# Two sample state-update products as row halves of the TensorE array, from keys and values kept twice

## What was changed

`Ktm` becomes 128 x 128: rows 0 to 63 hold the masked first 128 keys' half, rows 64 to 127 the masked second half. `vS` holds the 64 sample values twice, in rows 0 to 63 and 64 to 127. The two update products of a sample follow one another directly, each with 64 rows of stationary and moving data, from rows 0 to 63 and 64 to 127, into banks of their own; no projections stand between them. The second copy of the values comes from 16 further projection matmuls a head, which write the PSUM rows 64 to 127 of the bank. The second half of the keys is brought to the lower rows by a second multiply on VectorE into `ktT` and a transpose of 128 columns. The zero padding falls away. The mask constant is kept twice. The plans of banks and semaphores follow (`plan_sample`, `WO0`; not shown). At the points where two products stood apart, VectorE's evictions of a sample stand together as well.

```diff
...
@@ -318,7 +320,7 @@
         kt.append(at("kt%d" % i, o + 8704, (9, 256), BF16))
     vv = several("vv", R3 + 4352, 8, (512,), BF16) + several("vv8", R4 + 29696, 4, (512,), BF16)
     vS = several("vS", R4 + 13312, 2, (512,), BF16)
-    Ktm = several("Ktm", R4 + 15360, 2, (256,), BF16)
+    Ktm = several("Ktm", R4 + 15360, 2, (128,), BF16)
     AT = several("AT", R4 + 33792, 2, (128,), BF16)
     ATS = at("ATS", R4 + 34304, (64,), BF16)
     tA = several("tA", R3 + 12544, 2, (384,), F32)
...
@@ -1087,18 +1083,19 @@
                 e.wait_ge(*kt_ok.at(("k", h, u)))
                 free(e, key)
                 for j in range(3):
-                    w = 64 if t == 2 and j == 2 else 128
-                    ins = e.transpose(out=tbank[0][0:w, j * 128:(j + 1) * 128], in_=ktT[u % 2][:, j * 128:j * 128 + w],
+                    ins = e.transpose(out=tbank[0][:, j * 128:(j + 1) * 128], in_=ktT[u % 2][:, j * 128:(j + 1) * 128],
                                       identity=ident_b)
                 ins.then_inc(pj.sem, 1)
             elif kind == "v":
                 tb = key[2]
-                T = rows(tb)
                 if i == 0:
                     if tb == 0:
                         e.wait_ge(*ld_w[slot_of[("v", h)]].at(("v", h)))
                     free(e, key)
-                ins = e.matmul(fbank[B.of[key]][0:T, :], lhsT=hT[:, i, tb * 128:tb * 128 + T], rhs=slot(("v", h))[:, i, :],
+                if tb == 8:
+                    e.matmul(fbank[B.of[key]][0:64, :], lhsT=hT[:, i, 1024:1088], rhs=slot(("v", h))[:, i, :], start=(i == 0), stop=(i == 15))
+                first, T = (64, 64) if tb == 8 else (0, 128)
+                ins = e.matmul(fbank[B.of[key]][first:128, :], lhsT=hT[:, i, tb * 128:tb * 128 + T], rhs=slot(("v", h))[:, i, :],
                                start=(i == 0), stop=(i == 15))
                 if i == 15:
                     ins.then_inc(pj.sem, 1)
...
@@ -1144,22 +1141,22 @@
                                rhs=ATS[0:64, :], start=True, stop=True)
             ins.then_inc(mm.sem, 1)
 
-        def sample(h, s, dc):
-            if dc == 0:
-                if s == 0:
-                    e.wait_ge(*on_ok.at(("intra", h)))
-                    if h == 0:
-                        e.wait_ge(*pad_z.end())
-                e.wait_ge(*s0_bf.at(h * 16 + s))
-                for b in range(4):
-                    for d in range(2):
-                        ins = e.matmul(bankOS[:, b * 64 + 4 * s:b * 64 + 4 * s + 4], lhsT=S0b[s % 2][:, d, b * 128:(b + 1) * 128],
-                                       rhs=qdT[h % 2][:, d, 1024 + 4 * s:1028 + 4 * s], start=(d == 0), stop=(d == 1))
-                ins.then_inc(mm.sem, 1)
-                e.wait_ge(*ktm_ok.at((h, s)))
-            key = ("su", h, s, dc)
-            free(e, key)
-            group(e, key, pbank[B.of[key]], [(Ktm[s % 2][:, dc * 128:(dc + 1) * 128], vS[h % 2])])
+        def sample(h, s):
+            if s == 0:
+                e.wait_ge(*on_ok.at(("intra", h)))
+            e.wait_ge(*s0_bf.at(h * 16 + s))
+            for b in range(4):
+                for d in range(2):
+                    ins = e.matmul(bankOS[:, b * 64 + 4 * s:b * 64 + 4 * s + 4], lhsT=S0b[s % 2][:, d, b * 128:(b + 1) * 128],
+                                   rhs=qdT[h % 2][:, d, 1024 + 4 * s:1028 + 4 * s], start=(d == 0), stop=(d == 1))
+            ins.then_inc(mm.sem, 1)
+            e.wait_ge(*ktm_ok.at((h, s)))
+            for dc in range(2):
+                free(e, ("su", h, s, dc))
+            for dc in range(2):
+                half = slice(64 * dc, 64 * dc + 64)
+                e.matmul(pbank[B.of[("su", h, s, dc)]], lhsT=Ktm[s % 2][half, :], rhs=vS[h % 2][half, :],
+                         start=True, stop=True).then_inc(mm.sem, 1)
 
         def upd(h, tb, dc):
             key = ("u", h, tb, dc)
...
@@ -1212,15 +1209,12 @@
                 fill(1)
                 upd(h, tb, 1)
                 fill(2)
-                sample(h, ss[0], 0)
+                sample(h, ss[0])
                 fill(3)
-                sample(h, ss[0], 1)
                 fill(4)
                 if len(ss) > 1:
-                    sample(h, ss[1], 0)
+                    sample(h, ss[1])
                 fill(5)
-                if len(ss) > 1:
-                    sample(h, ss[1], 1)
                 on_t(h, tb)
                 fill(6)
                 fill(7)
...
@@ -1626,10 +1621,10 @@
                     e.activation(out=kt[h % 2][:, 3 * t:3 * t + 3, cols], in_=src, func=AF.Copy).then_inc(pja.sem, 1)
                 else:
                     e.activation(out=kt[h % 2][:, 6:8, cols], in_=src[:, 0:2, :], func=AF.Copy)
-                    e.activation(out=kt[h % 2][0:64, 8, cols], in_=src[0:64, 2, :], func=AF.Copy).then_inc(pja.sem, 1)
+                    half = slice(64 * dc, 64 * dc + 64)
+                    e.activation(out=kt[h % 2][half, 8, 0:128], in_=src[half, 2, :], func=AF.Copy).then_inc(pja.sem, 1)
             elif kind == "v" and key[2] % 2 == 0:
                 tb = key[2]
-                T = rows(tb)
                 e.wait_ge(*pj.at(key))
                 i = 8 * h + tb - 12
                 if tb == 8:
...
@@ -1637,8 +1632,8 @@
                         e.wait_ge(*mm.at(("su", h - 2, 15, 1)))
                 elif i >= 0:
                     e.wait_ge(*mm.at(("u", i // 8, i % 8, 1)))
-                dst = vring(h, tb) if tb < 8 else vS[h % 2][0:64, :]
-                e.activation(out=dst, in_=fbank[B.of[key]][0:T, :], func=AF.Copy).then_inc(pja.sem, 1)
+                dst = vring(h, tb) if tb < 8 else vS[h % 2]
+                e.activation(out=dst, in_=fbank[B.of[key]], func=AF.Copy).then_inc(pja.sem, 1)
             elif kind == "g":
                 _, h, c, t = key
                 c0, n = TQ[t]
...
@@ -2101,6 +2096,8 @@
                 i = h * 6 + u - 2
                 if i >= 0:
                     e.wait_ge(*pj.at(("tr", i // 6, i % 6)))
+                if t == 2:
+                    e.tensor_tensor(out=ktT[u % 2][:, 320:384], in0=fbank[B.of[key]][:, 256:320], in1=tA[u % 2][:, 256:320], op=ALU.mult)
                 e.tensor_tensor(out=ktT[u % 2][:, 0:n], in0=fbank[B.of[key]][:, 0:n], in1=tA[u % 2][:, 0:n],
                                 op=ALU.mult).then_inc(kt_ok.sem, 1)
             elif kind == "v" and key[2] % 2:
...
@@ -2233,17 +2230,15 @@
                 on_(h, tb)
                 ev(2)
                 sample(h, ss[0], 0)
+                sample(h, ss[0], 1)
                 scans()
                 ev(3)
-                sample(h, ss[0], 1)
-                scans()
                 ev(4)
                 if len(ss) > 1:
                     sample(h, ss[1], 0)
+                    sample(h, ss[1], 1)
                 scans()
                 ev(5)
-                if len(ss) > 1:
-                    sample(h, ss[1], 1)
                 on_t(h, tb)
                 scans()
                 ev(6)
...
@@ -2527,7 +2522,7 @@
                 e.wait_ge(*mm.at(("su", n // 16, n % 16, 1)))
             i = h * 16 + s
             e.wait_ge(*pja.at(("tr", h, 5)))
-            e.tensor_scalar(out=Ktm[s % 2][0:64, :], in0=kt[h % 2][0:64, 8, :], scalar1=cst[0:64, K_RM + s:K_RM + s + 1],
+            e.tensor_scalar(out=Ktm[s % 2], in0=kt[h % 2][:, 8, 0:128], scalar1=cst[:, K_RM + s:K_RM + s + 1],
                             scalar2=None, op0=ALU.mult).then_inc(ktm_ok.sem, 1)
             e.wait_ge(*s0_ld[i % 4].at(i))
             if i >= 2:
...
@@ -2551,10 +2546,6 @@
             load(key)
         e.wait_ge(*ld_c.end())
         e.wait_ge(*mm.at(("S", 3, 1)))
-        for i in range(2):
-            e.memset(vS[i][64:128, :], 0.0).then_inc(pad_z.sem, 1)
-            e.memset(Ktm[i][64:128, :], 0.0).then_inc(pad_z.sem, 1)
-        e.wait_ge(*pad_z.end())
         for h in range(4):
             for s in range(16):
                 masked_keys(h, s)
...
@@ -2753,7 +2744,7 @@
     c[:64, K_TRIUS:K_TRIUS + 64] = np.where(same & (js > is_), -1.0 / 16, 0.0)
     c[:64, K_MASKS:K_MASKS + 64] = np.where(same & (js <= is_), 1.0, 0.0)
     rm = (np.arange(64)[:, None] // 4) == np.arange(16)[None, :]
-    c[:64, K_RM:K_RM + 16] = rm
+    c[:, K_RM:K_RM + 16] = np.tile(rm, (2, 1))
     c[:64, K_SEL:K_SEL + 16] = rm * (-1.0 / 16)
     c[:, K_LAST:K_LAST + 2] = -1.0 / 16
     c[:, K_ONESM:K_ONESM + 128] = 1.0 / 2048
...
```

More of the change, by code:

```diff
@@ L102 @@
 for _n in range(8):
-    WO0 += [("su", 3, 12 + _n // 2, _n % 2), ("wo", 0, _n // 2, _n % 2)]
+    if _n % 2 == 0:
+        WO0 += [("su", 3, 12 + _n // 2, 0), ("su", 3, 12 + _n // 2, 1)]
+    WO0.append(("wo", 0, _n // 2, _n % 2))
     if _n == 6:
@@ L425, in build_program @@
     ktm_ok = Tally(nc, "s_pool_ktm")
-    pad_z = Tally(nc, "s_pool_pad_zero")
     mk_ok = Tally(nc, "s_dve_reset_masks")
@@ L615, in plan_stream, with plan_sample @@
             proj_bank(key, pja)
-    def plan_sample(h, s, dc):
-        if dc == 0:
-            mm.plan(("inter", h, s))
```

(27 more changed lines are left out.)

## The program it belongs to

```python
# per head; k_tail, v: the sample's 4 tokens; s: (256, 512)
o_inter = q_dec @ s
s_new   = exp(b_last)[:, None] * s + k_tail.T @ v
```

## Where the time went without the edit

| what | value |
|---|---|
| time, median of 3 runs | 2654.89 us (2651.4 to 3135.23) |
| profiled execution, span of the slowest core | 2650.2 us (cores 2642.6 to 2650.2) |
| granted TensorE clock, mean of a core | 0.992 to 0.994 |
| TensorE busy | 2556.7 us, 96% |
| VectorE, ScalarE, GpSimd busy | 1098.8, 651.5, 246.6 us |
| of the slice 375 to 510 us: TensorE, VectorE, ScalarE, GpSimd busy | 130.10, 77.07, 55.19, 45.93 us |
| `su` products, `Ktm` operations | 128 and 64 |
| waits of TensorE from 240 to 800 us, by what ended them | S0b (GpSimd) 6.8, S0q (VectorE) 6.5, S_all (VectorE) 5.0, oT (VectorE) 2.5, S0z (VectorE) 2.0, S0p (VectorE) 1.4 us |

### One profiled run, no edit

The page is one execution under the profiler, slowest core; times in us unless marked ns, Lnnn a source line. Parts: engine busy times, 40 slices in busy tenths (PEclk is TensorE's granted clock), DMA queues, the critical chain, the costliest instruction groups (busy, mean ns, idle before and its releaser), DMA issues.

```text
span 2650.2 us, 46044 instructions; the slowest of 8 cores (2642.6 to 2650.2 us)
## 1 busy us (share of the span) xinstructions
PE 2556.7 (96%) x17276; PEld 1287.7 (49%) x17276; DVE 1098.8 (41%) x1798; ACT 651.5 (25%) x1262; POOL 246.6 (9%) x260
## 2 busy tenths in 40 slices
PE   5899999999989999999999999999999999999998
PEld 2445555555544445555544444544444444444443
DVE  5544174746431012122143431554627364453726
ACT  4553153433621001112177000501010101001013
POOL 1000133333220000000000000000000000000000
PEclk9999999999999999999999999999999999999999
DMA  9297389787865567887744764666445553545443
GB/s 220 57 203 123 70 197 197 195 196 191 183 174 78 82 79 148 166 154 137 163 64 84 140 127 64 88 103 86 67 65 69 84 71 64 70 75 79 64 64 135
DMA packets 225946, 309.91 MB, mean 117 GB/s; under 512 B 9796, under 2 KB 169284, under 8 KB 220964
## 3 DMA queue, kind: packets, MB, share of 16 engines
q0 software_dynamic: 161808, 163.65, 44.5%
q1 hardware_dynamic: 63923, 143.32, 17.8%
HBM read 399.03 MB, written 48.74 MB: 169 GB/s over the span
## 4 chain that ended last, share of the span: by engine, by line
PE 90%; ACT 3%; DVE 2%; DMA 2%; issue 2%; SPq 0%; DVEq 0%; ACTq 0%; POOL 0%; POOLq 0%
PE bank L903 69%; PE bank L1113 3%; PE tbank L1113 2%; PE tbank L1101 2%; PE bank L1101 2%; PE bank L1282 2%; PE bank L1080 2%; PE tbank L1080 2%; PE bank L1379 1%; DMA m_x<-x_main 1%; PE bankOS L903 1%; DMA p_x<-x_pre 1%; PE bank L1315 1%; PE bank L1313 0%; DMA S0z<-sg_in 0%
## 5 line engine op out<-in xcount | busy, mean ns | idle before, releaser
L903 PE MATMUL bank<-hfT,wslot 128*128 128x512 bf16 (+1 forms) x3072 | 473.8, 317 | 0.0
L903 PE MATMUL bank<-hT,wslot 128*128 128x512 bf16 (+1 forms) x2368 | 434.2, 345 | 0.0
L903 PE MATMUL bank<-wslot,fT 128*128 128x512 bf16 x1920 | 422.0, 379 | 0.0
L2411 DVE TENSOR_TENSOR x<-bank,x 128x512 f32<-128x512 f32 x480 | 330.3, 691 | 92.4 <-DVE x L2411 51.1
L903 PEld LDWEIGHTS bank<-hfT,wslot 128*128 128x128 bf16 x3072 | 230.5, 98 | 243.9 <-issue 2.9
L903 PEld LDWEIGHTS bank<-hT,wslot 128*128 128x128 bf16 x2368 | 201.9, 98 | 224.7 <-issue 2.8
L903 PEld LDWEIGHTS bank<-wslot,fT 128*128 128x128 bf16 x1920 | 186.6, 98 | 226.2 <-issue 3.3
L1863 ACT ACTIVATE xs<-bank 128x512 f32<-128x512 f32 (+1 forms) x192 | 84.2, 471 | 797.4 <-PE bank L903 796.2
L2399 DVE SCALAR_TENSOR_TENSOR fT<-bank,xs 128x512 bf16<-128x512 f32 (+1 forms) x192 | 97.0, 532 | 373.6 <-ACT xs L1863 373.5
L2522 POOL DMA_DIRECT2D wslot<-w_in x74 | 71.4, 968 | 790.4 <-PE bank L1315 305.1
L903 PE MATMUL bank<-oT,wslot 128*128 128x512 bf16 (+1 forms) x768 | 119.9, 317 | 2.5 <-DVE oT L2165 2.5
(11 more groups left out here) (294 smaller groups left out, 2828.3 us busy)
## 6 DMA issues: line engine op xcount, KB each, us to landing
wslot<-w_ff POOLq DMA_DIRECT2D x31, 2048.0 KB, 19.8
wslot<-w_in POOLq DMA_DIRECT2D x14, 2048.0 KB, 22.0
u<-ub SPq DMA_DIRECT2D x256, 100.0 KB, 4.8
wslot<-w_in POOLq DMA_DIRECT2D x44, 512.0 KB, 9.9
wslot<-w_in POOLq DMA_DIRECT2D x18, 1024.0 KB, 18.8
S0p<-sg_in SPq DMA_DIRECT2D x32, 512.0 KB, 5.5
sg_s<-S0p SPq DMA_DIRECT2D x32, 512.0 KB, 5.6
S0q<-sg_in SPq DMA_DIRECT2D x24, 512.0 KB, 5.7
```

The source lines that it names most:

```text
L903: ins = e.matmul(out, lhsT=l, rhs=r, start=(i == 0), stop=(i == n - 1))
L2411: e.tensor_tensor(out=x1[tb][:, cg * 512:(cg + 1) * 512], in0=pbank[B.of[key]], in1=x1[tb][:, cg * 512:(cg + 1) * 512], op=ALU.add).then_i ...
```

## A guess before measuring

The prediction took TensorE's stream to bound the GLA stage: -13.4 + 12.8 + 0.8 + 5 = +5 us, less perhaps 4 for borders already paid, about +1 us. It forecast 2656 us, between 2644 and 2668.

## Measured

The kernel needs nearly the same time, 0.28% more.

| | before | changed |
|---|---|---|
| median of 8 runs each | 2655.8 us | 2662.34 us |
| ratio of the two | | 1.0028, 95% interval 1.0017 to 1.0039 |
| profiled execution: span of the slowest core | 2650.2 us | 2658.5 us |

The change makes the kernel slower by 0.28%, some 7.4 us: small, but clear of the noise. (In two of the 8 executions before, of 3135 and 3029 us, a whole die ran slower; the ratio leaves them out, the medians of the table, 6.5 us apart, do not.)

A forecast was written before the change was run, and what follows sets the result against it.

The forecast's parts named there:

- What bounds the stage: GLA stage: TensorE is busy 130 of 135 us, VectorE 77, GpSimd 46, so only changes to TensorE's stream count.
- Halves run together: Update products: two row halves run at the same time, so one 0.21 us product disappears for each of 64 samples, 13.4 us.
- Borders give it back: Entering and leaving the row halves on TensorE costs 0.10 us each; two borders a sample cost 64 x 0.20 = 12.8 us.
- The copy of the values: Doubled value products run as column pairs, nearly free; their borders add 4 heads x about 2 x 0.10 = 0.8 us.
- The 4 us "for borders already paid": Taken off the sum, perhaps 4 us: small products before the pair already expose a load, so that border may cost less.
- The wait, mis-sized: The pair needs both banks free at once, the second just read by VectorE: 0.1 us at some 50 places, 5 us.

## Afterwards

### Why the prediction held its range and mis-sized the wait

The forecast was a slight loss, 2656 us within 2644 to 2668; the kernel takes 2662.34 us, against 2655.8 us before. In what follows, work is the length of the GLA stage less TensorE's waits and less what a lower clock costs, as a mean of 8 cores.

- **What bounds the stage.** The forecast took TensorE's stream as the bound. That holds: VectorE's and GpSimd's busy time fell, GpSimd's by 23 us, and gained nothing. But VectorE's order of work set how long that stream stood, as the last point below shows.
- **Halves run together.** Forecast from column halves elsewhere in the kernel, 0.01 us apart. The row halves do the same: the second product of a pair starts at most 0.01 us behind the first, and both fit in 0.39 us. Gain 64 x 0.21 = 13.4 us.
- **Borders give it back.** Each change between full products and halves was forecast to cost 0.10 us, two of them a sample, 12.8 us. Measured 0.07 to 0.08 us in (0.28 against 0.20) and 0.10 to 0.11 out (0.32 against 0.21 or 0.22), 64 x 0.18 = 11.5 us. The reason given, that weights do not load under work of another shape, is borne out: the load behind a pair begins 0.004 us ahead of its product, where behind a full update product it begins 0.21 us ahead. A kernel with halves but never two together, so borders without the gain, took 2669.28 us, 14.4 us more than before. The page "TensorEngine Tiling (Array Packing)" of the Trainium skill, section "Key Properties", says that changing the tiling mode, and not merely the tile, drains TensorE; the traces agree, with these 0.07 to 0.11 us at each border.
- **The copy of the values.** Forecast +0.8 us for borders of the second copy's products. Measured 0.01 us for a group of 16 (3.58 us against 3.57) and nothing for the groups of 12 in other heads (2.71 us in both): the 64-column products had their borders before. The error was to add a cost without looking at what the old form paid.
- **Missed: transposes.** The eight key transposes of 64 columns are now full ones, and the 24 groups of three transposes cost 4.2 us of the stream instead of 5.8. I had not counted this.
- **The 4 us "for borders already paid".** The forecast took them off its sum without a working. Measured, the cheaper borders give 1.3 us and the free copy 0.8 us; the transposes, not counted, give another 1.6. That the work came out near the forecast (-5.1 us against about -4) is partly luck. The measured parts (-13.4 + 11.5 - 1.6) make -3.5 us; where the other 1.6 us of work went is not shown.
- **The wait, mis-sized.** The forecast put 5 us on both banks being needed at once. The mechanism was right. The step that failed is the term "0.1 us on average at some 50 such places", all of it added wait: the wait for VectorE's read of the prompt update became 0.73 us at 29 places. It rose from 5.0 to 21.1 us, so 16 us were added, and all waits of the stage rose by 13.6 us, from 23.4 to 37.0 us. I had read the slack in one block where VectorE was punctual (eviction 524.98 to 525.73, product 525.79) and not in the blocks where a scan of 0.96 us and a subtraction of 0.56 us stand ahead of the eviction, and where VectorE stands idle for 1.01 us ahead of that scan until ScalarE has made its input; there TensorE waited up to 2.1 us.

The main cause of the outcome is this wait. With the same products put one chunk of projections later, the wait for the prompt update fell to 6.5 us and the kernel took 2650.4 us. With full-row products as before and only the new order, the waits of the stage rose to 37.8 us and the kernel took 2673.41 us. The stage of the changed kernel is 8.3 us longer in the profiled executions: +13.6 us of waits, -5.1 of work, -0.2 of clock; the median time rose by 6.5 us. Against the forecast (about +1 us: work -4, waits +5) the work came out 1 us better and the waits 8.6 us worse; the range of 12 us to either side held that, the central value did not foresee it.

### What to carry to other kernels

Running two half-height products together saves one product (0.21 us for 512 columns) but costs two borders (0.18 us): a lone pair between full products about breaks even. By the same figures several pairs in a row, or halves beside others of the same shape, would gain, since they share two borders; no run here tried this with row halves. Placing two products side by side also asks for both banks at the same moment; look at the worst block, and at what stands ahead of the eviction in the other engine's program, before judging the slack. Here one more chunk of other work between the last user of the bank and the pair was worth 10 to 12 us, more than the packing itself.

### What the runs showed of the hardware

- A border between full products and row halves costs TensorE 0.07 to 0.10 us on the way in and 0.10 to 0.11 us on the way out, whether one half is used or two; leaving column halves costs 0.10 us (0.31 against 0.21). Across the border the next weight load begins only 0.004 us ahead of its product, against 0.21 us behind a full update product of the kernel before.
- A second product in the unused column half beside each of 16 products costs nothing (3.58 us for 32 products against 3.57 for 16).
- Idle time of TensorE can cost twice. With full rows side by side, a wait of 2.21 us was followed by a stretch at the lower clock (granted 0.50, 1.2 GHz) that lost about 1.7 us; on the mean of 8 cores the clock took 6.8 us of that kernel's stage and 2.8 us of the changed one's. Whether the clock falls is not settled by the wait alone: it fell at 14 of 15 waits of 2.7 us and at 9 of 24 waits of 2.1 to 2.2 us of that kernel, and at 3 of 24 waits of 2.1 us of the changed one. After such a wait of 2.08 us core 1 kept a granted clock of 1.00, while core 7 of the same kernel, after 2.09 us at the same place of the program, fell to 0.52.
